# One list of steps over both layers, with six FFN up steps inside the tail of each attention

## What was changed

All engines now walk one list of steps. Pass 0 of each layer takes its up steps in another order: four of sub 0 (EARLY) stand among the sample block's steps, two of sub 1 among the last output projections. Those six have their own PSUM pairs (FIRST), and the first four products lie in columns of XT that nothing reads any more. GpSimd, not ScalarE, modulates pass 0's second piece. At the pass seams the scaling is cut into parts of two feature groups. At the layer seam the w_in loads and the first projections of layer 1 stand among the last down steps. The first tile of each layer has four query columns in place of 128 in its gMLP and output projections.

```diff
-        self.lo = 128 if self.blks[0].kv_only else 0
+        self.lo = 252 if self.blks[0].kv_only else 0
...
+NWG, NWD, NCV = 5, 3, 3
+EARLY, NROW = (0, 2, 4, 6), 4
+FIRST = (0, 0, 2, 0, 2, 0, 2, 0)
+IN_TAIL = 6
...
+        self.order = list(EARLY) + [v for v in range(2 * NF) if v not in EARLY] if p == 0 else list(range(2 * NF))
...
+    def pair_at(t):
+        return FIRST[t] if t < len(FIRST) else (6, 2, 0)[(t - len(FIRST)) % 3]
...
+    def act(A, v):
+        out, f = [("act", A, v)], v // 2
+        if v % 2:
+            if f + NWG < NF:
+                out += [("lup", A, f + NWG)]
+            elif not A.last:
+                out += [("lup", passes[A.l][A.p + 1], f + NWG - NF)]
+            if f in (3, 5, 7):
+                out += [("ldn", A, (f - 3) // 2)]
+        return out
...
+        def up():
+            return [("up", front, first_ups[0])]
+
+        def taps():
+            v = first_ups.pop(0)
+            return [("cw", front, v)] + (act(front, front.order[front.at[v] - 1]) if front.at[v] else [])
...
+            if tail == 0:
+                out += up()
+            out += [("wo", before, p) for p in h1]
+            if tail == 1:
+                out += [("fn", front, 0), ("fr", front, 0)]
+            if tail == 0:
+                out += [("fn", front, 1)] + taps()
...
+            out += [("mask", B, 0), ("sc", B, 1)] if attn else []
+            out += [("xadd", before, p) for p in h1]
+            if tail == 1:
+                out += [("fs", front, (0, 0)), ("fs", front, (0, 1))]
+            if tail == 0:
+                out += [("fr", front, 1)] + up()
...
+            out += [("mask", B, 1), ("pv", B, 0)] if attn else []
+            if tail == 0:
+                out += [("fs", front, (1, 0)), ("fs", front, (1, 1))] + taps() + up() + [("ot", B, 0), ("fs", front, (1, 2)), ("fs", front, (1, 3)), ("close", front, 0)]
...
+            out += [("on", B, 0)] if attn else []
+            if tail == 1:
+                out += [("fs", front, (0, 2)), ("fs", front, (0, 3))]
+            if tail == 0:
+                out += taps() + up()
+            if not long:
+                out += [("wo", before, p) for p in h2]
...
+            if tail == 1:
+                out += [("edge", front, 0), ("fq", front, 1)]
+            if tail == 0:
+                out += taps()
+        assert not pairs_left
+        for p in range(4):
+            if p % 2 == 0:
+                out += up()
+            out += [("wo", tiles[-1], p), ("xadd", tiles[-1], p)]
+            if p % 2 == 0:
+                out += taps()
+        return out
...
+    def ffn(l):
+        out = []
+        for A in passes[l]:
+            for i in range(IN_TAIL if A.p == 0 else 0, 2 * NF):
+                out += [("up", A, A.order[i]), ("cw", A, A.order[i])] + (act(A, A.order[i - 1]) if i > 0 else [])
+            out += act(A, 2 * NF - 1) + ([("cv", A, 0)] if A.last else [])
+            if not A.last:
+                nxt = passes[l][A.p + 1]
+                beside = {0: [("fq", nxt, 0)], 1: [("front", nxt, 0), ("fq", nxt, 1)], 2: [("fn", nxt, 0), ("fr", nxt, 0)],
+                          3: [("fn", nxt, 1)] + [("fs", nxt, (0, j)) for j in range(2)], 4: [("fs", nxt, (0, j)) for j in range(2, 4)] + [("fr", nxt, 1)],
+                          5: [("fs", nxt, (1, j)) for j in range(2)], 6: [("fs", nxt, (1, j)) for j in range(2, 4)] + [("close", nxt, 0)]}
+                down = {m: [("ldn", A, m + NWD)] for m in range(8 - NWD)}
+            elif l == 0:
+                tiles, blks = plans[1]
+                z, u = gelus(tiles[1])[0:2], gelus(tiles[1])[2:4]
+                beside = {0: [("lwin", 1, 0), ("tab", 1, 0), ("sq", tiles[0], 0)], 1: [], 2: [("nrm", tiles[0], 0)] + modulate(tiles[0])[:4],
+                          3: modulate(tiles[0])[4:] + [("sq", tiles[1], 0)], 4: [("nrm", tiles[1], 0)] + modulate(tiles[1])[:4],
+                          5: modulate(tiles[1])[4:], 6: gelus(tiles[0])[:1], 7: gelus(tiles[0])[1:] + [("lnst", B, 0) for B in tiles[0].full] + heads_of(blks[0])}
+                down = {0: [("ldn", A, 3), ("lwin", 1, 1)], 1: [("ldn", A, 4)], 2: [("ldn", A, 5), ("lwin", 1, 2)], 3: [("ldn", A, 6)], 4: [("ldn", A, 7)]}
+            else:
+                beside, down = {}, {m: [("ldn", A, m + NWD)] for m in range(8 - NWD)}
+            for m in range(8):
+                out += beside.get(m, []) + [("dn", A, m)] + down.get(m, []) + ([("y", A, m)] if l == 1 else [])
+        return out
...
+    steps += opening_first() + attention(0) + ffn(0) + opening_second() + attention(1) + ffn(1)
...
-        actT = cb.take([NF, 780], BF16)
...
+        def act_row(A, f, B):
+            if early(f, B):
+                return XT[:, 2 * f:2 * f + 2, 0:128].bitcast(BF16)[:, :, 0:B.OW // 2]
+            o = 390 * f if f < NROW else 390 * NROW + 780 * (f - NROW) + A.W0 * B.s
+            return cb.view(at_act + 2 * o, [B.OW], BF16)
...
+                elif kind == "fs" and X.p == 0 and arg[0] == 1:
+                    A, (q, j) = X, arg
+                    x0, w, c, pw = A.pieces[q]
+                    e.wait_ge(*DVE_NORM.at((A.n, q, j)))
+                    for i in range(2):
+                        k = 2 * j + i
+                        ins = e.tensor_scalar(hF[:, k, c:c + pw], tmpF[j % 2][:, i, 0:pw], MOD[l][:, 32 + k, 0:1], MOD[l][:, 24 + k, 0:1], ALU.mult, ALU.add)
+                    ins.then_inc(*POOL_HF.up((A.n, q, j)))
...
+                    elif B is blks[-1]:
+                        e.wait_ge(*DVE_HALO.at(((l, 0), "h")))
...
-                    add(A, 0)
-                    if nxt:
-                        front(nxt)
-                    add(A, 1)
-                    if nxt:
-                        scaled_ffn(nxt, 0)
-                    add(A, 2)
-                    add(A, 3)
-                    if nxt:
-                        scaled_ffn(nxt, 1)
-                        close(nxt)
...
-                        if not A.last and m in (1, 2):
...
-                            norm_ffn(passes[l][A.p + 1], m - 1)
-                        if l == 0 and A.last and m in (3, 5):
-                            norm_x(plans[1][0][(m - 3) // 2])
...
-                    for m in range(NWD, 8):
-                        load_down(l, A.p, m)
-                        if l == 0 and A.last and m - NWD < 3:
...
-                            load_win(1, m - NWD)
```

More of the change, by code:

```diff
@@ L84, with layer_tiles @@
 NLATE = 36
-def layer_flow(l):
+NWG, NWD, NCV = 5, 3, 3
+EARLY, NROW = (0, 2, 4, 6), 4
+FIRST = (0, 0, 2, 0, 2, 0, 2, 0)
+IN_TAIL = 6
+def layer_tiles(l):
     cols = list(range(l, 20))
     tiles = [Tile(l, i, cols[2 * i:2 * i + 2]) for i in range(10)]
[L90 to L193, removed]
@@ L196 @@
+    return tiles, [B for T in tiles for B in T.blks]
 class Sub:
@@ L219, in turn, with back, last_in, pair @@
     def turn(self, v):
[L220 to L225, removed]
+        return 2 * NF * self.p + self.at[v]
+    def back(self, v, n):
+        i = self.at[v] - n
+        if i >= 0:
+            return self.n, self.order[i]
+        return None if self.p == 0 else ((self.l, self.p - 1), 2 * NF + i)
+    def last_in(self, pair):
+        return next(v for v in range(2 * NF - 1, -1, -1) if self.pair(v) == pair)
+    @staticmethod
+    def pair_at(t):
+        return FIRST[t] if t < len(FIRST) else (6, 2, 0)[(t - len(FIRST)) % 3]
+    def pair(self, v):
+        return self.pair_at(self.turn(v))
+    def pair_before(self, v):
+        t = self.turn(v)
+        back = next((n for n in range(1, t + 1) if self.pair_at(t - n) == self.pair_at(t)), None)
+        return None if back is None else self.back(v, back)
 def ffn_passes(l):
-    t0 = 255 if l == 0 else 384
+    t0 = 254 if l == 0 else 384
     total = NPT - t0 + 160
-    widths = [total // 6 + (1 if i < total % 6 else 0) for i in range(6)]
+    widths = [2 * (total // 12 + (1 if 2 * i < total % 12 else 0)) for i in range(6)]
     widths[5] -= 160
@@ L240, in build_nc, with layer @@
+def layer(kind, X):
+    if kind in ("ada", "lada", "mod"):
+        return 0
+    return X if isinstance(X, int) else X.l
 def build_nc(values):
@@ L308, in build_nc @@
         hA = [ca.take([8, 256], BF16) for _ in range(2)]
-        at_tmp = ca.raw(2 * 2 * 256 * 4)
-        tmp = [ca.view(at_tmp + 2048 * i, [2, 256], F32) for i in range(2)]
+        tmp = [ca.take([2, 256], F32) for _ in range(2)]
         rstd = ca.take([256], F32)
@@ L322, in build_nc @@
         tab = ca.view(at_tables, [2304], F32)
+        at_gz = ca.raw(2 * 2112)
+        gz = [ca.view(at_gz + 2048 * i, [512], F32) for i in range(2)]
+        qkb = ca.take([640], BF16)
+        uT = [ca.take([4, 256], BF16) for _ in range(2)]
+        NVG, NQK, NV = 4, 4, 5
+        at_vr = ca.off
+        vr = [ca.take([2, 66], BF16) for _ in range(NV)]
         at_wout = ca.off
@@ L419, in build_nc @@
         ACT_CONV, ACT_CC, ACT_SILU = sig("act_conv"), sig("act_cached"), sig("act_silu")
```

(170 more changed lines are left out.)

1180 lines of the change are left out of this document (569 added, 611 removed).

## The computation

```python
h = _rmsnorm(x, p['g_attn']) * (1 + sc_a) + sh_a
q, k, v, zu, zv = jnp.split(h @ p['w_in'], IN_SPLITS, axis=-1)
...
a_out = attend(q, k, v, p['sinks'])
u = jax.nn.gelu(zu)
vg = _layernorm(jax.nn.gelu(zv)..., p['ln_g'], p['ln_b'])
s_out = _spatial_gate(u, vg, p['w_s'], p['b_s'])
x = x + g_a * (jnp.concatenate([a_out, s_out], axis=-1) @ p['w_out'])
h = _rmsnorm(x, p['g_ffn']) * (1 + sc_f) + sh_f
hu = h @ p['w_ffn_in']                      # 1024 -> 2 x 2816
ext = jnp.concatenate([conv_prev.astype(hu.dtype), hu], axis=1)
conv = p['conv_b'] + sum(p['conv_w'][j] * ext[:, j:j + t] for j in range(CONV_W))
gate, up = jnp.split(conv, 2, axis=-1)
x = x + g_f * ((jax.nn.silu(gate) * up) @ p['w_ffn_out'])
```

## Where the time went without the edit

| | |
|---|---|
| time, median of 3 | 1774.12 us (1773.23 to 1774.2) |
| profiled execution, time | 1774.99 us |
| profiled execution, span of the slowest core | 1773.5 us |
| spans of the eight cores | 1760.8 to 1773.5 us |
| TensorE busy | 1588.8 us (90%) |
| VectorE / ScalarE / GpSimd busy | 1125.1 / 991.2 / 706.7 us |
| mean granted TensorE clock, by core | 0.960 to 0.966 |

### One profiled run, no edit

One profiled execution on the slowest core, in us unless ns is written; L12 is line 12 of the kernel. 1 busy time (PEld: TensorE's weight loads), 2 busy tenths in 40 slices (PEclk: granted clock), 3 DMA queues, 4 the chain that ended last, 5 costly groups with the idle time before them and its releaser, 6 DMA issues.

```text
span 1773.5 us, 32587 instructions; the slowest of 8 cores (1760.8 to 1773.5 us)
## 1 busy us (share of the span) xinstructions
PE 1588.8 (90%) x11519; PEld 1010.6 (57%) x11572; DVE 1125.1 (63%) x2227; ACT 991.2 (56%) x1792; POOL 706.7 (40%) x954
## 2 busy tenths in 40 slices
PE   1578998859999999999988789987799999999998
PEld 1346666535555555555544566655566666656665
DVE  0256657549973897479723566674799369847972
ACT  2466767546662666267713667765466446626750
POOL 3266565614440443034402566654254134403430
PEclk9989999969999999999998899998899999999999
DMA  9965542337763676357395022106296568747836
GB/s 163 208 145 96 120 86 37 38 59 123 117 105 66 102 116 110 66 83 124 90 160 90 13 40 43 27 3 95 51 149 106 105 137 136 112 78 155 130 70 131
DMA packets 64077, 172.23 MB, mean 97 GB/s; under 512 B 12960, under 2 KB 28832, under 8 KB 63408
## 3 DMA queue, kind: packets, MB, share of 16 engines
q0 software_dynamic: 49040, 146.00, 50.8%
q1 hardware_dynamic: 14880, 24.14, 4.4%
HBM read 301.47 MB, written 11.49 MB: 176 GB/s over the span
## 4 chain that ended last, share of the span: by engine, by line
PE 81%; DVE 5%; DMA 5%; ACT 4%; issue 3%; POOL 1%; DVEq 0%; ACTq 0%; POOLq 0%; SPq 0%
PE ps_ring L465 27%; PE ps_qkv L465 19%; PE ps_pv L706 17%; PE ps_scores L465 13%; DMA sb_OV<-w_in 2%; DMA sb_OV<-w_ffn_out 1%; ACT sb_OV L811 1%; DVE sb_OV L1025 1%; DVE sb_OV L1106 1%; PE ps_scores L601 1%; PE ps_pv L465 1%; PE ps_pv L618 1%; DMA sb_OV<-w_ada 1%; DVE sb_OV L1058 1%; ACT sb_OV L847 1%
## 5 line engine op out<-in xcount | busy, mean ns | idle before, releaser
L465 PE MATMUL ps_ring<-sb_OV 128*128 128x256 bf16 (+5 forms) x3605 | 542.0, 309 | 50.3 <-DVE sb_XT L1070 17.4
L465 PEld LDWEIGHTS ps_ring<-sb_OV 128*128 128x128 bf16 x3624 | 352.8, 102 | 218.2 <-issue 72.6
L1302 POOL TENSOR_TENSOR sb_OV<-sb_OV 128x368 bf16<-128x368 f32 (+2 forms) x264 | 260.8, 988 | 538.8 <-ACT sb_OV L918 538.0
L465 PE MATMUL ps_qkv<-sb_OV 128*128 128x370 bf16 (+4 forms) x1982 | 348.0, 329 | 16.5 <-DVE sb_OV L1046 12.1
L706 PE MATMUL ps_pv<-sb_OV 128*128 128x368 bf16 (+2 forms) x2112 | 348.9, 328 | 14.7 <-DVE sb_XT L1146 7.7
L706 PEld LDWEIGHTS ps_pv<-sb_OV 128*128 128x128 bf16 x2112 | 208.3, 99 | 152.6 <-issue 23.7
L465 PEld LDWEIGHTS ps_qkv<-sb_OV 128*128 128x128 bf16 x2016 | 198.0, 99 | 152.2 <-issue 28.4
L465 PE MATMUL ps_scores<-sb_OV 128*128 128x370 bf16 (+2 forms) x1408 | 241.5, 324 | 0.0
L465 PEld LDWEIGHTS ps_scores<-sb_OV 128*128 128x128 bf16 x1408 | 137.4, 98 | 89.7
L913 ACT ACTIVATE sb_OV<-ps_scores,sb_small 128x368 f32<-128x368 f32 (+2 forms) x176 | 117.1, 666 | 109.7 <-PE ps_scores L465 109.7
L913 ACT ACTIVATE sb_OV<-ps_ring,sb_small 128x368 f32<-128x368 f32 (+2 forms) x176 | 117.0, 666 | 102.4 <-PE ps_ring L465 102.4
(11 more groups left out here) (133 smaller groups left out, 1688.8 us busy)
## 6 DMA issues: line engine op xcount, KB each, us to landing
sb_OV<-w_ffn_in POOLq DMA_DIRECT2D x132, 512.0 KB, 6.5
sb_OV<-w_ffn_out POOLq DMA_DIRECT2D x48, 704.0 KB, 8.8
sb_OV<-w_ada POOLq DMA_DIRECT2D x48, 512.0 KB, 9.1
sb_XT<-xT SPq DMA_DIRECT2D x7, 1024.0 KB, 8.8
yT<-sb_XT SPq DMA_DIRECT2D x2, 2944.0 KB, 11.6
sb_OV<-w_in POOLq DMA_DIRECT2D x4, 1024.0 KB, 28.2
sb_OV<-w_out POOLq DMA_DIRECT2D x2, 2048.0 KB, 36.4
sb_XT<-xT POOLq DMA_DIRECT2D x3, 1024.0 KB, 35.2
```

The costliest lines, as they stand in the source:

```text
L465: ins = e.matmul(out, a, b, start=i == 0, stop=i == len(pairs) - 1)
L1302: e.tensor_tensor(actT[:, f, o:o + B.OW], conv[0][i][:, 0:B.OW], conv[1][i][:, 0:B.OW], ALU.mult)._wait_ge(*ACT_SILU.at((A.n, v))).then_in ...
```

## A guess before measuring

TensorE was taken to bound the kernel, with VectorE close behind, though TensorE idles in the tails and layer seam. The terms 31.4 - 14 + 10 + 4 + 10 + 2 gave 43 us less: 1731 us, range 1712 to 1756.

## Measured

The edit saved 1.6% of the run time.

The changed kernel takes 1745.53 us (median of four runs) against 1774.16 us: ratio 0.9836, 95% interval 0.9817 to 0.9855, so 28.6 us less. The time forecast was 1731 us, with a range of 1712 to 1756.

The account below looks back on a forecast made before the run.

Parts of the forecast that it names:

- 15.7 us of TensorE leaves each FFN, less 7 us for the longer chain: Attention tails: six up steps moved into each take 31.4 us off both FFNs; the longer chain costs 14 in all.
- GpSimd scales piece 1 and VectorE waits for it: Tails: GpSimd's eight operations, three times a 565 ns one's width, delay VectorE's sample-block normalization; within the 7 us per tail.
- A fuller TensorE keeps its clock, 5 us per tail: Tails of both layers: a fuller TensorE keeps its clock and shortens the tail's projections, 5 us each, 10 in all.
- The pass seams lose 4 of their 7.7 us of waiting: Pass seams: of 7.7 us of waiting for VectorE, about 4 should go.
- 10 us at the layer seam: Layer seam: an earlier w_in load and layer 1's first projections between the last downs save 10 of 22.9 idle us.
- Narrower first tiles, 2 us: Narrower first tiles: 192 matmuls save an estimated 10 ns each, put at 2 us.

## Looking back

### Why the total came out inside the range, and which steps failed

**Main cause of the outcome.** The forecast was 1731 us, 43 us less than before, with a range of 1712 to 1756. The kernel became 28.6 us faster (1774.2 to 1745.5), and three re-orderings carry that, each undone alone or on the kernel without tail steps. The first FFN pass's normalization ahead of the sample block's chain is worth 15 to 17 us (with it back in its old places, and no tail steps, 1761.0 us against 1743.6). The pass seams' scaling in parts is worth 13 us (1758.4 us with it whole). Layer 1's norms and first projections among layer 0's last down steps are worth 8 us (1753.7 us with the old order). These add up to more than 28.6 us, since 4.4 us were lost in the attention ahead of the tails and the slowest core gained about 5 us less than the median one. The six up steps per tail, the largest term of the forecast, bring nothing net: without them the kernel takes 1743.6 us.

**"15.7 us of TensorE leaves each FFN, less 7 us for the longer chain": the step that failed.** The size of the work was right: six steps were put at 2.62 us each, and a step takes 2.66 us in layer 0 and 2.51 in layer 1. Two things were missed.
First, the price of the longer chain. With the steps the tail up to the last output projection is 11 to 12 us longer than without them by the medians of the cores (61.0 us against 50.1 in layer 0, 61.2 against 49.6 in layer 1), not 7. The best that the steps give shows once a load that the change made late (the next point) is issued earlier: 1735.0 us against 1743.6 without steps, so 8.7 us for both layers, where 31.4 less 14 was put down. (Without steps half of the cores also waited for that load, but only for 0.6 to 1.3 us in a layer. The kernel without steps and with the load ahead wasn't run.)
Second, a new wait, which took that away again. GpSimd issues the weight loads in line with its products. The product of the fifth up step is the first that is written where w_out lay, so it now waits 11.5 us until the last addition to XT is done, and the load of the sixth group of up weights waits behind it; TensorE then waits for w_ffn_in, 8.7 us in all on the slowest core, and runs the next step at half clock (5.37 us in place of 2.66). With that one load issued ahead of the product the kernel takes 1735.0 us. The load was issued at 410.42 us, as the product ended. The Trainium skill ("DMA: Bandwidth & Descriptors", section "Anatomy of one DMA — SWDGE (gpsimd) path") says that DMA engines don't wait on semaphores, and that any wait happens on the issuing sequencer before dispatch. The trace agrees: what held the load up was a wait on GpSimd, its issuer, and the load landed 10.12 us after it had been issued.

**"GpSimd scales piece 1 and VectorE waits for it": the mechanism is in the trace, a cost in the time isn't.** VectorE waits 2.6 us for it in layer 0's tail. One operation takes 827 ns, where three times the width of a 565 ns one suggested 1.7 us. With ScalarE in its place the kernel takes 1743.7 us, which is no difference here; the late load may hide one.

**"A fuller TensorE keeps its clock, 5 us per tail": partly.** The mean clock of the tails on the slowest core rose from 0.76 and 0.80 to 0.84 and 0.89, not to 1; without the up steps it is 0.76 and 0.83. The chain still leaves gaps, such as one of 4.3 us before the transposes of the sample block's output, and the clock falls after them: in the slowest core's trace it is 0.74 from 390 to 400 us. The share that the clock alone gave wasn't measured.

**What was not seen at all.** The prediction priced no gain for moving the normalization. The waits were there to be read in the tail of layer 0, in the kernel before:

```profile
PE ps_qkv L465 <- ACT sb_OV L788: 7.9, 1, 7.9
PE ps_ring L465 <- DVE sb_XT L1070: 5.6, 1, 5.6
```

TensorE waited 7.9 us for the squares of piece 1, which stood behind ScalarE's modulation of piece 0, and 5.6 us for additions to XT that stood behind the scaling of piece 1. This unpriced gain took the place of the one forecast for the steps. That the total landed within 15 us is luck: the largest term gave nothing, and a gain of about its size that nobody had priced came in.

**"The pass seams lose 4 of their 7.7 us of waiting": the mechanism was right, the size too small.** All of it went, and the clock didn't drop in the gaps any more: before, it had been at half for 3.4 us at each of the two longer gaps, which costs 1.7 us each. Together that is 11 us by the stages; the run that undid it was 13 us slower.

**"10 us at the layer seam": about right in size.** The old order alone costs 8 us, all of it in the stretch behind the last down step (40.2 against 32.1 us). The last down stage became 3 us shorter as well (70.4 to 67.4), as the wait for w_ffn_out in it fell from 6.9 to 2.7 us while more projections moved into it; with the old order the wait is 4.7 us, so the change of order explains only a part of its fall.

**"Narrower first tiles, 2 us": nothing of it shows.** The attention ahead of the tails became 4.4 us longer by the medians of the cores (553.1 to 557.5), and longer in every variant. In layer 1's part of it the clock was low for 20.5 us where it had been 13.7. Which part of the change does that wasn't tried.

### What to carry to other kernels

Before work is moved into a gap, follow every queue that the moved step touches, also those that issue loads: a product that must wait for a buffer holds back each load behind it on the same engine, and the bill comes in a later stage. Price a wait on TensorE as the wait and the slower matmuls behind it. A gap that a long in-order chain leaves is better closed by taking foreign work out of the chain than by putting other work into it: here taking the normalization out of the sample block's way gave 15 to 17 us, six up steps in each tail at best 8.7.

### What the runs showed of the hardware

In the traces TensorE's granted clock is at one of two levels: on the slowest core of the changed kernel 1553 us at 2.4 GHz and 145 us at 1.2 GHz. A pause of 4.9 us in full-speed work was followed by a step of 5.37 us where one takes 2.66, so 16 matmuls at 1.2 GHz, and the next step was at 2.4 GHz again. The rows of this stretch give the mean clock in the third column from the end:

```profile
410.00:420.00 10.00, 5.90 (x36) 3.24 (x34) 8.54 (x15) 5.16 (x9) 7.24 (x10) 0.96 0.70 135
420.00:430.00 10.00, 9.21 (x41) 4.71 (x42) 4.12 (x7) 3.54 (x6) 1.55 (x2) 0.70 1.05 162
430.00:440.00 10.00, 10.00 (x62) 5.87 (x61) 9.41 (x16) 6.46 (x12) 5.64 (x7) 1.00 1.00 169
```

The Trainium skill ("TensorE: Matmul & The Clock Gate", "What's actually happening") says that the default state is throttled and that activity releases the throttle. The trace bears out the second part: the clock came back behind one step of matmuls.

The eight cores run the same program, and still their spans differ by 21.3 us with the steps in the tails (1721.9 to 1743.2) and by 11.9 us with the load ahead (1720.6 to 1732.5). Much of the difference sits in the last part of layer 0's attention and the up steps behind it: that stretch took 161.9 us on one core and 171.7 on another. Up to the last output projection the two were 4.0 us apart, behind it 5.8 more: the one core waited 1.7 us for w_ffn_in there and kept its clock, the other waited 4.9 and ran the next step at half clock. The metric is the slowest core, so the late load counts for more in the time (10.6 us) than on the median core (4.8 us).
